# Seven block products instead of eight for the input blocks z and xbc and the mLSTM branch blocks of a decoder layer

## The diff under test

The ten blocks z and xbc and the four blocks br1 are computed by seven products, with forms, weight sums and result sums of their own. The convolution's sample part is done for all 12 tiles at once at its end. The conditioning blocks 8 to 19 are moved from behind each br1 block to ahead of it, the last one staying behind. The main parts:

```diff
-def ada_beside(i):
-    return range(N_ADA_FIRST + 3 * i, N_ADA_FIRST + 3 * i + 3)
+def ada_before(i):
+    return range(N_ADA_FIRST, N_ADA_FIRST + 2) if i == 0 else range(N_ADA_FIRST + 3 * i - 1, N_ADA_FIRST + 3 * i + 2)
...
-         + [x for i in range(4) for x in [("br1", i)] + [("ada", n) for n in ada_beside(i)]]
+         + [x for i in range(4) for x in [("ada", n) for n in ada_before(i)] + [("br1", i)]] + [("ada", N_ADA_LAST - 1)]
...
-FAST = {x: n for n, x in enumerate(QKV_BLOCKS)}
+IN_BLOCKS = [("z", 0), ("z", 1)] + [("xbc", i) for i in range(6)] + [("z", 2), ("z", 3)]
+BR1_BLOCKS = [("br1", i) for i in range(4)]
+FAST_BLOCKS = IN_BLOCKS + QKV_BLOCKS + BR1_BLOCKS
+FAST = {x: n for n, x in enumerate(FAST_BLOCKS)}
...
+            for n, (name, i) in enumerate(IN_BLOCKS):
+                sum_weights(name, i)
...
             pool.wait_ge(ml_out, NS + 4)
+            sum_weights("br1", 0)
             for i in range(3):
                 pool.dma_start(rows_p[i], rowv[:, i, :]).then_inc(rows1_loaded, 16)
...
+            sum_weights("br1", 1)
             pool.wait_ge(group_done, done("gate1", 3))
...
+            sum_weights("br1", 2)
+            sum_weights("br1", 3)
...
-                dense_block("z", i, uT)
+                fast_block("z", i, uT)
             for i in range(4):
-                dense_block("xbc", i, uT)
+                fast_block("xbc", i, uT)
...
             ssd_in(0)
+            fast_emptied(len(IN_BLOCKS))
...
             for i in range(4):
-                dense_block("br1", i, proj[:, 0:8, :])
-                for n in ada_beside(i):
+                for n in ada_before(i):
                     ada_block(n)
                     if n > N_ADA_FIRST:
                         ada_spread(n - 1)
+                fast_block("br1", i, proj[:, 0:8, :])
+            ada_block(N_ADA_LAST - 1)
+            ada_spread(N_ADA_LAST - 2)
             ada_spread(N_ADA_LAST - 1)
...
+            def z_rest(i):
+                n = FAST["z", i]
+                act.wait_ge(sums_out, SUMS * n + 4)
+                t = out_quarter("z", i, 1, 0)
+                nc.scalar.activation(t, t, ACT.Silu).then_inc(z_silu, 1)
+                act.wait_ge(sums_out, SUMS * n + 5)
+                t = out_tile("z", i, 1)
+                nc.scalar.activation(t, t, ACT.Silu).then_inc(z_silu, 1)
...
+            def make_forms(x, forms):
+                F5, F6, F7, F3 = forms
+                do(v.tensor_tensor(F5, corner(x, 0, 1), corner(x, 1, 1), ALU.subtract), forms_ready)
+                do(v.tensor_tensor(F6, corner(x, 0, 0), F5, ALU.subtract), forms_ready)
+                do(v.tensor_tensor(F7, corner(x, 0, 1), corner(x, 0, 0), ALU.subtract), forms_ready)
+                do(v.tensor_tensor(F3, corner(x, 1, 0), F6, ALU.subtract), forms_ready)
...
+            make_forms(uT, in_forms)
...
+            for i in range(1, 6):
+                if i > 1:
+                    conv(2 * i - 2)
+                fast_second("xbc", i)
+                if i == 1:
+                    conv(0)
+                conv(2 * i - 1)
+                fast_third("xbc", i)
+                fast_last("xbc", i)
...
+            make_forms(proj[:, 0:8, :], br1_forms)
             for i in range(4):
-                merge_half(1, 2 * i)
-                merge_half(1, 2 * i + 1)
-                dve.wait_ge(rows1_loaded, 16 * 7)
-                for n in ada_beside(i):
-                    row_pieces(n)
+                if i:
+                    row_pieces(N_ADA_FIRST + 3 * i - 2)
+                    row_pieces(N_ADA_FIRST + 3 * i - 1)
+                fast_second("br1", i)
+                fast_third("br1", i)
+                if i == 0:
+                    dve.wait_ge(rows1_loaded, 16 * 7)
+                row_pieces(N_ADA_FIRST + 3 * i)
+                fast_last("br1", i)
+                dve.wait_ge(c11_out, FAST["br1", i] + 1)
+                for m in range(2):
+                    n = 16 + 2 * i + m
+                    s, t = proj[:, 20 + 2 * i + m, :], merged[:, 2 * i + m, :]
+                    dve.wait_ge(gate_ready, n + 1)
+                    do(v.tensor_tensor(s, s, br1_out[:, m, :], ALU.mult))
+                    v.tensor_tensor(t, t, s, ALU.add).then_inc(gate_used, 1)
+                    dve.wait_ge(gate_used, n + 1)
```

More of the change, by code:

```diff
@@ L207, in program @@
         sx = cpad[:, 512:512 + 12 * 56].rearrange("p (i j k) -> p i j k", i=12, j=NSEQ)
-        cin = cpad[:, 1536:1536 + 2 * NT].rearrange("p (b t) -> p b t", b=2)
+        cins = [cpad[:, 1536:1536 + 2 * NT].rearrange("p (b t) -> p b t", b=2), proj[:, 30:32, :]]
+        taps = cpad[:, 1536:1536 + 384].rearrange("p (i j t) -> p i j t", i=12, j=NSEQ)
         tail = cpad[:, 2720:2720 + 12 * 35].rearrange("p (i t) -> p i t", i=12)
@@ L289, in corner, with forms_of, parts_of, sums_of @@
             return t[:, 4 * k:4 * k + 4, h * HALF:(h + 1) * HALF]
-        def out_quarter(i, h, m):
-            return proj[:, qkv_tile(2 * i) + m, h * HALF:(h + 1) * HALF]
+        def forms_of(name):
+            return {"qkvo": qkv_forms, "br1": br1_forms}.get(name, in_forms)
+        def parts_of(name):
+            return {"qkvo": qkv_parts, "br1": br1_parts}.get(name, in_parts)
+        def sums_of(name):
+            return br1_sums if name == "br1" else in_sums
+        def out_tile(name, i, m):
+            if name == "xbc":
+                return cins[i % 2][:, m, :]
+            if name == "br1":
+                return br1_out[:, m, :]
+            return proj[:, qkv_tile(2 * i) + m if name == "qkvo" else 12 + 2 * i + m, :]
+        def out_quarter(name, i, h, m):
+            return out_tile(name, i, m)[:, h * HALF:(h + 1) * HALF]
         a_loaded = [sem(f"a_loaded{i}") for i in range(RING)]
@@ L489, in _, with add, sum_weights @@
             store(pool_old, pool_raw[:, TS * D:15 * D])
[L491 to L498, removed]
+            g_ = nc.gpsimd
+            def add(dst, x, y):
+                g_.tensor_tensor(dst, x, y, ALU.add).then_inc(weight_sums, 1)
+            def sum_weights(name, i):
+                b, n = AT[name, i], FAST[name, i]
+                XT1, XT2, XT4 = sums_of(name)
+                pool.wait_ge(w_loaded[b % RING], 16 * (b // RING))
+                if n:
+                    pool.wait_ge(group_done, product(*FAST_BLOCKS[n - 1], 5))
+                add(XT1, quarter(b, 0, 0), quarter(b, 0, 1))
+                pool.wait_ge(weight_sums, WSUMS * n + 1)
+                add(XT2, XT1, quarter(b, 1, 1))
+                add(quarter(b, 0, 1), quarter(b, 0, 1), quarter(b, 1, 1))
+                pool.wait_ge(weight_sums, WSUMS * n + 2)
+                if n:
+                    pool.wait_ge(group_done, product(*FAST_BLOCKS[n - 1], 6))
+                add(XT4, XT2, quarter(b, 1, 0))
+            for n, (name, i) in enumerate(IN_BLOCKS):
+                sum_weights(name, i)
+                if n == 5:
+                    pool.wait_ge(m_ready, 1)
+                    store(mm_p, G[64:68, 4, 511:512])
+                    store(mm_s, G[64:68, 4, 512:NT])
+                    pool.wait_ge(rows_ready, 1)
+                    pool.dma_start(rowcopy[0:16, :], G[0:16, 2, :]).then_inc(rows_copied, 16)
+                    pool.dma_start(rowcopy[16:20, :], G[64:68, 3, :]).then_inc(rows_copied, 16)
+                    pool.dma_start(rowcopy[20:24, :], G[64:68, 5, :]).then_inc(rows_copied, 16)
             pool.wait_ge(conv_tail, 12)
@@ L798, in _ @@
                     mm(PS[:, 6, 0:80], cc("rep", 32), tg[0:32, 4, :], start=True, stop=True).then_inc(rep_psum, 1)
-                dense_block("xbc", i, uT)
+                fast_block("xbc", i, uT)
             for i in range(2, 4):
-                dense_block("z", i, uT)
-            pe.wait_ge(conv_silu, 12)
+                fast_block("z", i, uT)
+            pe.wait_ge(conv_silu, 13)
             pe.wait_ge(tok_ready, 4)
@@ L1303, in fast_copies, with fast_c11 @@
                     act.wait_ge(sums_out, SUMS * (n - 1) + 2)
-                nc.scalar.copy(kept1, PS[:, 0, 0:HALF]).then_inc(p1_kept, 1)
+                nc.scalar.copy(parts_of(name)[0], PS[:, 0, 0:HALF]).then_inc(p1_kept, 1)
+            def fast_c11(name, i):
                 act.wait_ge(group_done, product(name, i, 3))
-                nc.scalar.copy(out_quarter(i, 0, 0), PS[:, 0, 0:HALF]).then_inc(c11_out, 1)
+                nc.scalar.activation(out_quarter(name, i, 0, 0), PS[:, 0, 0:HALF], ACT.Silu if name == "z" else ACT.Copy
+                                     ).then_inc(c11_out, 1)
             def ada_copy(n):
@@ L1343, in row_exponentials @@
                 do(nc.scalar.activation(G[64:68, 6, :], G[64:68, 6, :], ACT.Exp), rowexp_ready)
[L1345 to L1353, removed]
@@ L1366, in _, with conv_out @@
[L1366 to L1371, removed]
+            def conv_out(t):
+                act.wait_ge(conv_pre, t + 1)
+                o = proj[:, t, 0:TP]
```

(107 more changed lines are left out.)

119 lines of the change are left out of this document (45 added, 74 removed).

## What the kernel has to compute

```
z, xbc, dt, q, k, v, ig, fg, og, up, gl = split(u @ w_in)      # u: 544 x 1024; z 1024, xbc 1536 columns
y = sum(shifted(xbc, k) * conv_w[k] for k in range(4)) + conv_b # causal, per column
xbc = silu(y)                                                   # feeds the SSD scan
y_ssd = rms_norm(ssd_scan(xbc, dt, ...) * silu(z))
y_m = head_norm(mlstm_scan(q, k, v, ig, fg)) * mlstm_norm_w * sigmoid(og)
g = sigmoid(gl + gate_b)
merged = g[0] * (y_ssd @ w_br_ssd) + g[1] * (y_m @ w_br_mlstm) + g[2] * (y_pool @ w_br_pool)
out = merged @ w_out
shift, scale, gate = split(c @ w_ada + b_ada)                   # conditioning, two of these per layer
# then a layer norm and a mixture of 16 experts
```

## The kernel as it stood

| | |
|---|---|
| Time, median of 3 runs | 1373.17 us (1372.69 to 1375.08) |
| Profiled execution: its own time, its span | 1375.78 us, 1374.0 us |
| TensorE matmuls busy | 1299.5 us (95%) |
| VectorE, ScalarE, GpSimd busy | 551.3 us (40%), 242.4 us (18%), 207.0 us (15%) |
| Chain that ended last | PE 84%, DMA 7%, DVE 6%, ACT 2% |
| z and xbc, on TensorE | from 50.06 us to 199.57 us |
| br1 and conditioning beside it, on TensorE | from 928.76 us to 1013.96 us |
| One GpSimd weight sum, one VectorE result sum, in the q, k, v blocks | 1.27 us, 0.44 us |

### One profiled run, no edit

How to read it: one execution, slowest core, us unless ns; L and a number is a source line. 1 busy time by engine, 2 the same in 40 slices (tenths; PEclk the granted TensorE clock), 3 DMA queues, 4 the chain that set the end, 5 groups by cost and what they waited for, 6 DMA issues and landing times.

```text
span 1374.0 us, 15122 instructions
## 1 busy us (share of the span) xinstructions
PE 1299.5 (95%) x6068; PEld 950.7 (69%) x6068; DVE 551.3 (40%) x1068; ACT 242.4 (18%) x362; POOL 207.0 (15%) x246
## 2 busy tenths in 40 slices
PE   5999999999999999999999999999989998999954
PEld 2688888877877788888888777777658744444421
DVE  0628424554448132225446443431345372111117
ACT  1122211121111010012222222210001111111114
POOL 0000004980002233410000001110000010000020
PEclk9999999999999999999999999999999999999987
DMA  9711331221523212222122345556571644999843
GB/s 386 273 65 62 94 97 55 89 93 47 201 93 153 92 62 92 98 97 85 43 84 72 125 154 184 158 178 247 232 294 47 216 158 159 355 345 363 324 147 117
DMA packets 46611, 214.24 MB, mean 156 GB/s; under 512 B 5456, under 2 KB 19120, under 8 KB 32328
## 3 DMA queue, kind: packets, MB, share of 16 engines
q1 hardware_dynamic: 32720, 158.18, 31.8%
q0 software_dynamic: 13824, 55.13, 11.7%
HBM read 181.60 MB, written 32.05 MB: 155 GB/s over the span
## 4 chain that ended last, share of the span: by engine, by line
PE 84%; DMA 7%; DVE 6%; ACT 2%; issue 1%; SPq 0%; DVEq 0%; POOL 0%; ACTq 0%; POOLq 0%
PE PS L683 43%; PE PS L698 11%; PE PS L1223 6%; PE PS L1124 4%; PE PS L1241 3%; DMA ring<-in_wstream 3%; DMA proj<-in_wexp 3%; PE PS L1071 1%; PE PS L739 1%; PE PS L825 1%; PE PS L1011 1%; PE PS L856 1%; DMA ring<-in_wexp 1%; PE PS L1001 1%; PE PS L774 1%
## 5 line engine op out<-in xcount | busy, mean ns | idle before, releaser
L683 PE MATMUL PS<-uT,ring 128*128 128x272 f32 x1920 | 455.6, 395 | 0.2 <-ACTq L1349 0.2
L683 PEld LDWEIGHTS PS<-uT,ring 128*128 128x128 f32 x1920 | 360.4, 190 | 85.1 <-issue 14.4
L683 PE MATMUL PS<-proj,ring 128*128 128x272 f32 x768 | 181.2, 393 | 2.5 <-ACT proj L1396 1.6
L683 PEld LDWEIGHTS PS<-proj,ring 128*128 128x128 f32 x768 | 144.6, 190 | 34.8 <-issue 2.8
L1223 PE MATMUL PS<-proj,work 128*128 128x512 f32 x160 | 71.4, 599 | 4.0 <-DMA proj<-in_wexp 4.0
L1124 PE MATMUL PS<-ring,merged 128*128 128x256 f32 x256 | 58.3, 386 | 0.0
L1223 PEld LDWEIGHTS PS<-proj,work 128*128 128x128 f32 x160 | 29.9, 192 | 39.1 <-issue 37.9
L1124 PEld LDWEIGHTS PS<-ring,merged 128*128 128x128 f32 x256 | 48.7, 193 | 8.1 <-issue 1.6
L2196 DVE TENSOR_TENSOR work<-work,PS 128x256 f32<-128x256 f32 x16 | 6.7, 421 | 110.3 <-ACT work L1554 109.3
L698 PE MATMUL PS<-uT,ring 128*128 128x272 f32 x192 | 48.0, 393 | 1.1 <-DVEq L1717 1.1
L698 PE MATMUL PS<-work 128*128 128x272 f32 x192 | 47.9, 392 | 0.0
(11 more groups left out here) (459 smaller groups left out, 1560.0 us busy)
## 6 DMA issues: line engine op xcount, KB each, us to landing
ring<-in_wstream SPq DMA_DIRECT2D x79, 1024.0 KB, 5.0
proj<-in_wexp SPq DMA_DIRECT2D x10, 3072.0 KB, 13.7
ring<-in_wexp SPq DMA_DIRECT2D x6, 3072.0 KB, 11.9
expert_rows<-proj SPq DMA_DIRECT2D x16, 512.0 KB, 12.7
proj<-in_caug POOLq DMA_DIRECT2D x10, 514.0 KB, 5.9
out_cm_s<-proj POOLq DMA_DIRECT2D x10, 514.0 KB, 5.0
proj<-in_wstream SPq DMA_DIRECT2D x4, 1024.0 KB, 9.3
expert_rows<-proj POOLq DMA_DIRECT2D x1, 4096.0 KB, 14.2
```

Source lines behind the costliest of these rows:

```text
L683: last = mm(acc(mi)[:, h, :], wblk(b % RING, kt, mi), rhs[:, kt, h * HALF:(h + 1) * HALF], start=kt == 0, stop=kt == KT - 1)
```

## Timing with the edit

New time over old: 0.9925, so faster.

| | time, median | ratio to before, 95% interval |
|---|---|---|
| before, in the same comparison | 1374.89 us (1372.69 to 1375.49) | 1 |
| after the change | 1365.31 us (1362.65 to 1365.94) | 0.9925 [0.991, 0.994] |

The change is faster by 9.6 us, where 19.8 us were forecast. The profiled execution after took 1365.61 us, its span is 1363.4 us. TensorE's matmuls went from 1299.5 to 1280.0 us busy, VectorE's work from 551.3 to 610.6 us, GpSimd's from 207.0 to 284.9 us.

The account below looks back on a forecast made before the run. TensorE was taken to bound the kernel at both changed places. The terms 25.7 - 2.7 - 1.5 - 0.7 - 2.5 + 1.5 gave 19.8 us saved, so 1353.4 us, between 1348.5 and 1360.5 us.

Parts of the forecast that it names:

- The saving itself: Ten input and four mLSTM branch blocks: seven products replace a dense block, saving 1.83 us each, 25.7 us in all.
- The branch forms and the first sums hide behind the last fill and two conditioning blocks: Start of the branch stage: VectorE's forms and GpSimd's first weight sums were taken as hidden; no cost was given.
- What was foreseen for the branch stage: Branch blocks: weights land late and GpSimd's two sums must follow, 2 to 3 us of stalls, counted as 2.5 us.
- The output blocks' earlier loads: Branch stage: two output blocks load earlier, which pays back 1.5 us of the stalls.
- the forms: Before the first z block: VectorE makes four input forms, ending near 52.7 us, so TensorE loses 2.7 us.
- late sums: Input (xbc) blocks: sums that TensorE waits for have only 1.83 us of slack; 1.5 us given to stalls.
- VectorE's load of work: xbc blocks: two convolutions and five sums take VectorE about 8.4 us in 12.8 us, so they fit.
- The start of the scan: Scan after the input blocks: starts 0.7 us late, since z's last Silu now follows the last sum.
- The way to slower: xbc blocks: mutual slowing makes VectorE need 14.6 us; with late branch weights about 1379 us; chance of slower 0.03.

## Afterwards

### Why the prediction was wrong

The forecast was 1353.4 us, 19.8 us saved, and faster; measured were 1365.31 us, 9.6 us saved. The direction was right, the size was not, and the main cause is one wait that was not seen: VectorE stood 7.1 us for the transfers of the constant rows, and the branch stage took 9.0 us longer than with these transfers issued first. In the forecast's own terms the branch stage gained 0.7 us where 6.3 us were due (7.3 - 2.5 + 1.5), and the input blocks 9.5 us where 14.1 us were due (18.3 - 2.7 - 1.5).

- **The saving itself, 1.83 us in each of 14 blocks, 25.7 us: right.** (The product is 25.6 us. The row of 256 records holds four dense blocks, not eight; 14.7 us is a quarter of it, as used.) With GpSimd's sums in the input blocks cut to 8 columns and the transfers of the constant rows put first, which takes both costs named below away, the kernel took 1347.15 us, 26.5 us under the kernel before; about 3 us of that are waits of the kernel before that went too.

- **The step that failed, and the main cause: "The branch forms and the first sums hide behind the last fill and two conditioning blocks".** They do hide from TensorE, but not from GpSimd's own queue. GpSimd also issues the transfers of the constant rows, and the change puts the first block's four weight sums ahead of them. The issue moved 8.6 us later against the work it follows (919.9 instead of 911.3 us), and since the change also runs two conditioning blocks first, ring loads came at the same time (4.3 MB beside the rows, 1.0 MB before the change): the last transfer landed 17.2 us after its issue, 9.4 us before the change. By an estimate from these figures neither would have hurt alone: issued at 923.05 us and under way for 9.4 us, or issued 8.6 us earlier and under way for 17.2 us, the rows would have landed by 932.5 us, and VectorE was ready for them at 933.3 us. As it was, VectorE, which does its work in order, stood 7.1 us at the row additions, and the last sums and the merge of the first branch block came late behind them. So late, the merge met GpSimd's weight sums of the second block, which cost it 2.9 us more. TensorE waited 1.9 and 5.7 us; behind that the clock granted from 951 to 955 us was 0.53, near 1.2 of 2.4 GHz, and a product took 3.7 us. With the row transfers put ahead of the weight sums all of this is gone: the branch stage took 83.6 instead of 92.65 us, and the kernel 1353.68 us, 11.6 us less. Putting the conditioning blocks behind the branch blocks again instead gave 1358.53 us and no wait for the rows: both halves were needed for the loss.

- **That 1353.68 us is the forecast to 0.3 us, by luck.** In that run two errors cancel: its input blocks gained 11.2 us where 14.1 us were forecast, and its branch stage 9.7 us where 6.3 us were.

- **What was foreseen for the branch stage did not happen.** The forecast put 2 to 3 us on weight sums that come late after each block's load. TensorE had no such wait after the change. The output blocks' earlier loads paid back 1.8 us (waits for loads of 1.23 and 1.42 us became one of 0.88 us); 1.5 us were forecast. A wait for VectorE ahead of the output blocks went from 0.95 to 0.28 us.

- **The input blocks: right mechanism, sizes too small.** The forecast gave 2.7 us to the forms and 1.5 us to late sums. The forms cost 3.94 us of waiting and 1.7 us more because the first product ran at a granted clock of 0.62 (54 to 58 us), and late sums cost 3.7 us in xbc0, xbc1 and z3. A form beside GpSimd was priced at 2.24 us; two took 2.23 us and one 2.92 us. What was underrated is everything behind: small operations of VectorE's chain on the gate rows that met a weight sum paid for it (one of 0.15 us took 1.04 us). With GpSimd's sums cut to 8 columns TensorE reached the scan at 181.86 us (189.81 us after the change, 181.3 us due), and the kernel took 1357.70 us. So VectorE's load of work, which the forecast counted as 8.4 us of 12.8, was no limit by itself; the collisions were.

- **The start of the scan**, 0.7 us forecast: the wait there was 0.64 us, 0.34 us before.

- **The way to slower**, VectorE and GpSimd slowing each other nearly all the time, did not come: GpSimd was busy 51.6 us of the 135 us from 55 to 190 us, and VectorE's sums that read PSUM were never slowed (0.44 us throughout). The time given for it, 1379 us, was not added up.

Added up on the traces: the input blocks gained 9.5 us of 18.3, the branch stage 0.7 us of 7.3, and the rest of the kernel 0.4 us, 10.6 us between the profiled spans. The cause of that last part stays open: the same code behind the branch stage took between 347.2 and 354.4 us in the traces of these kernels.

### What to carry to other kernels

When work is added to an engine's queue, ask not only whether that work is hidden, but what stands behind it in the same queue, above all transfers that the engine issues: a transfer here cost its issuer half a microsecond (0.50 to 0.57 us), and the seven put first won the branch stage 9.0 us. An engine moved from idle to busy beside VectorE is paid for in VectorE's chain of small operations, so price every operation of that chain in the stretch. Moving the sums helps only if VectorE idles at the new place: moved from the forms to the scaling of the input, they cost as much as before. (A place where it idles was not tried.) Then reordered transfers should be checked against the loads that run beside them in the new order.

### What the runs showed of the hardware

- VectorE and GpSimd shut each other out for whole instructions. In the changed kernel an addition of one column (4x1) that takes 0.15 us alone took 1.04 us beside a weight sum (it ran from 79.11 to 80.15 us, the sum from 78.87 to 80.13 us), and a form of 1088 columns went from 1.29 to 2.23 us; a GpSimd sum of 8 columns went from 0.20 to 1.25 us beside a form. VectorE's sums of a PSUM and an SBUF operand kept 0.44 us throughout. VectorE, in the changed kernel (start, length, line):

```profile
78.16 0.91 DVE L1765 TENSOR_TENSOR_SCAN G<-G,mp 4x128 f32<-4x128 f32 x1
...
79.11 1.04 DVE L1767 TENSOR_TENSOR mp<-G 4x1 f32<-4x1 f32 x1
...
82.75 0.44 DVE L1718 TENSOR_TENSOR proj<-PS,work 128x272 f32<-128x272 f32 x1
...
83.73 0.15 DVE L1767 TENSOR_TENSOR mp<-G 4x1 f32<-4x1 f32 x1
```

  The Trainium skill says this in "SBUF — State Buffer", section "SBUF: two separate sides": a port pair is shared by the two, "an exclusive lock, not a bandwidth split", held for the whole instruction, against VectorE operations with two SBUF inputs (where GpSimd's operation reads SBUF) or in a two-port mode. The traces agree: the form, with two SBUF inputs, went from 1.29 to 2.23 us, and the sum with one input in PSUM stayed at 0.44 us.

- GpSimd issuing transfers did not slow VectorE: with the transfers first, the forms that ran beside the seven issues took 1.29 us each, and only the last, beside a weight sum, 2.42 us.

- An idle stretch of 3.9 us ahead of z was followed by a granted clock of 0.62, part of the time at 1.2 instead of 2.4 GHz. In the kernel with the row transfers first, whose start is the same program, the gate rows ended later, the stretch was 3.0 us and the clock stayed at 1.00; the first product took 1.9 instead of 3.5 us. In two more kernels with this start (conditioning blocks behind again, and dense branch blocks) the stretch was 3.5 us and the granted clock behind it 0.57 and 0.61. The busy times by window (window, its length, matmuls, weight loads, VectorE, ScalarE, GpSimd, granted clock, DMA share, GB/s), of the changed kernel and then of that one:

```profile
54.00:58.00 4.00, 4.00 (x12) 3.00 (x12) 0.92 (x1) 0.83 (x2) 0.34 (x1) 0.62 0.99 344
```

```profile
54.00:58.00 4.00, 4.00 (x19) 3.29 (x19) 2.29 (x4) 1.71 (x3) 0.49 (x1) 1.00 1.03 360
```

  So the same start differs by 1.6 us in its first product from one execution to the next, and an experiment on the start has to be read from its trace, not from its time alone.
